# Three gated branch products and the output projection of a decoder layer, written as one program instead of four stages

**Profiler page.** The page is one execution under the profiler, slowest core; times in us unless marked ns, Lnnn a source line. Parts: engine busy times, 40 slices in busy tenths (PEclk is TensorE's granted clock), DMA queues, the critical chain, the costliest instruction groups (busy, mean ns, idle before and its releaser), DMA issues. The chain is left out here.

```text
span 2641.8 us, 39363 instructions
## 1 busy us (share of the span) xinstructions
PE 2549.9 (97%) x16007; PEld 2493.8 (94%) x16007; DVE 1242.7 (47%) x2241; ACT 559.2 (21%) x1049; POOL 119.5 (5%) x178
## 2 busy tenths in 40 slices
PE   7999999999999999998899899999999999999998
PEld 6999999999987799998899799999899999999998
DVE  6444444444463453443454533452644444444445
ACT  5111111111132232233322111232411111111102
POOL 0000000000020110001100100002000000000000
PEclk8999999999999999999999899999999999999999
DMA  4111111111004432112321320301211111111101
GB/s 164 43 38 47 48 48 48 48 48 48 32 1 152 151 105 69 49 45 73 114 109 56 123 86 20 140 32 48 80 48 48 48 48 48 48 48 48 48 0 73
DMA packets 107950, 169.44 MB, mean 64 GB/s; under 512 B 5053, under 2 KB 90301, under 8 KB 107480
## 3 DMA queue, kind: packets, MB, share of 16 engines
q1 hardware_dynamic: 95976, 123.56, 14.1%
q0 software_dynamic: 11888, 44.67, 5.2%
HBM read 146.65 MB, written 21.57 MB: 64 GB/s over the span
## 5 line engine op out<-in xcount | busy, mean ns | idle before, releaser
L437 PE MATMUL ps<-uh,stream_high 128*128 128x352 f32 (+1 forms) x2448 | 806.0, 329 | 21.4 <-DVEq L1837 11.0
L438 PE MATMUL ps<-uh,stream_low 128*128 128x352 f32 (+1 forms) x2448 | 793.2, 324 | 0.0
L439 PE MATMUL ps<-ul,stream_high 128*128 128x352 f32 (+1 forms) x2448 | 789.0, 322 | 0.0
L437 PEld LDWEIGHTS ps<-uh,stream_high 128*128 128x128 f32 x2448 | 469.3, 192 | 33.8 <-issue 23.1
L438 PEld LDWEIGHTS ps<-uh,stream_low 128*128 128x128 f32 x2448 | 468.7, 191 | 1.6 <-issue 1.0
L439 PEld LDWEIGHTS ps<-ul,stream_high 128*128 128x128 f32 x2448 | 469.0, 192 | 0.0
L437 PE MATMUL ps<-ffn_hid_h,ffn_d_h 128*128 128x352 f32 (+1 forms) x1056 | 339.9, 322 | 3.4 <-DVE x L627 3.3
L437 PE MATMUL ps<-uh,ffn_up_h 128*128 128x352 f32 (+1 forms) x1056 | 338.4, 320 | 2.3 <-DVE ffn_up_l L582 2.3
L438 PE MATMUL ps<-ffn_hid_h,ffn_d_l 128*128 128x352 f32 (+1 forms) x1056 | 340.1, 322 | 0.0
L439 PE MATMUL ps<-ffn_hid_l,ffn_d_h 128*128 128x352 f32 (+1 forms) x1056 | 338.5, 321 | 0.0
L438 PE MATMUL ps<-uh,ffn_up_l 128*128 128x352 f32 (+1 forms) x1056 | 337.6, 320 | 0.0
(11 more groups left out here) (302 smaller groups left out, 2466.6 us busy)
## 6 DMA issues: line engine op xcount, KB each, us to landing
stream_raw<-in_w_in SPq DMA_DIRECT2D x25, 1024.0 KB, 5.6
stream_raw<-in_w_gate SPq DMA_DIRECT2D x22, 1024.0 KB, 5.3
ffn_raw_up<-in_w_up SPq DMA_DIRECT2D x22, 1024.0 KB, 7.2
ffn_raw_d<-in_w_down SPq DMA_DIRECT2D x22, 1024.0 KB, 4.8
merge_b_cache<-in_cache_win_kv POOLq DMA_DIRECT2D x6, 1024.0 KB, 6.9
x_kept<-x POOLq DMA_DIRECT2D x1, 4128.0 KB, 19.1
x_again<-x_kept SPq DMA_DIRECT2D x1, 4128.0 KB, 14.0
load_tok<-in_x_prompt SPq DMA_DIRECT2D x8, 512.0 KB, 7.1
```

What stands on the lines that cost most here:

```text
L437: pe.matmul(out, w_high, a_high, start=first, stop=False)
L438: pe.matmul(out, w_low, a_high, start=False, stop=False)
L439: return pe.matmul(out, w_high, a_low, start=False, stop=last)
```

**Timings so far.**

| what | value |
|---|---|
| device time, median of 3 (lowest to highest) | 2643.64 us (2639.08 to 2645.03) |
| the profiled execution: its own time, its span | 2643.58 us, 2641.8 us |
| TensorE matmul (PE) busy, matmuls | 2549.9 us (97%), 16007 |
| VectorE (DVE) busy | 1242.7 us (47%) |
| ScalarE (ACT) busy | 559.2 us (21%) |
| GpSimd (POOL) busy | 119.5 us (5%) |
| mean granted TensorE clock | 0.978 of full speed |
| DMA, mean over the span | 64 GB/s |
| one cache load of 1024 KB (`merge_b_cache`), issue to landing | 6.9 us |

**Computes.**

```python
def ffn_half(x, g, wg, wu, wd):
    return x + 0.5 * swiglu(rms_norm(x, g), wg, wu, wd)

def mem_attend(qm, kv):                       # branch C, 4 heads, 256 memory rows
    ...
def pool_mixer(z_hist, z_new, pos0, w_pool_l, pool_scale_l):   # branch B, trailing means
    ...
def dilated_sample(q, kv_buf, k_new, v_new, bias_j, dil, window):   # branch A, one new token per sample
    ...
    scores = jnp.einsum('nthd,ntjhd->nhtj', q, kg,
                        preferred_element_type=jnp.float32) * (1.0 / math.sqrt(q.shape[-1]))
    logits = jnp.where(valid[None, None], scores + bias_j.T[None, :, None, :], NEG_INF)
    ...
def merge(a_out, b_out, c_out, gates, w_oa_l, w_ob_l, w_oc_l, w_out_l):
    m = (gates[:, :, 0] * (a_out @ w_oa_l) + gates[:, :, 1] * (b_out @ w_ob_l)
         + gates[:, :, 2] * (c_out @ w_oc_l))
    return m @ w_out_l

    def block(x, l, mix_fn):
        x = ffn_half(x, g_ffn1[l], w1_gate[l], w1_up[l], w1_down[l])
        u = rms_norm(x, g_mix[l])
        qkv, z, qm, gates = split_proj(u, w_in[l])
        a_out, b_out, c_out, states = mix_fn(qkv, z, qm)
        dt = x.dtype
        x = x + merge(a_out.astype(dt), b_out.astype(dt), c_out.astype(dt), gates,
                      w_oa[l], w_ob[l], w_oc[l], w_out[l])
        x = ffn_half(x, g_ffn2[l], w2_gate[l], w2_up[l], w2_down[l])
        return x, states
```

**Change tried.** The stages merge_c, merge_b, merge_a and mix_out become one stage, `blend`, with one block of instructions per engine: 24 steps (C, B, A, 8 each) without engines meeting in between, then the output projection. The pooling job runs in units 2 to 41 and the samples' attention from unit 42 on (6 units a step). A branch's input is loaded into the single buffer `late.low`, copied rounded to `late.high`, and subtracted in place; branches B and A load it after the last output products of the branch before have read the columns. The split of `mix` for the output projection is put into the last step. The samples' queries are no longer spread over partitions by TensorE through PSUM; they are written to DRAM and read back by 12 broadcasting DMAs into two slots. In front, each group's bias goes to a tile of its own, asked for at block 3 of the group before, the waits on stores are made slot by slot, and each group starts one unit later. Work tiles of the side jobs move into one shared region (`m.outer`), which later holds x.

```diff
-U_GROUP = [UNITS * PAIR_G[g + 1] + 1 for g in range(NG)]
+U_GROUP = [UNITS * PAIR_G[g + 1] + 2 for g in range(NG)]
...
+            groups[0].load_bias(gp)
             jobs.gpsimd(gp)
             for g in range(NG):
-                groups[g].gpsimd(gp)
+                groups[g].gpsimd(gp, groups[g + 1] if g + 1 < NG else None)
+            for g in range(NG):
+                groups[g].stores_over(gp)
...
-    def gpsimd(self, gp):
+    def load_bias(self, gp):
+        if self.prev:
+            gp.wait_ge(self.prev.bias_ready, 1)
         for i, h in enumerate(self.head_at):
             row = self.m.bias_rows[self.g, self.g * HG + h, :]
-            gp.dma_start(self.logit[:, i, :], bass.AP(row.tensor, row.offset, [[1, P], [1, 2 * P]])
+            gp.dma_start(self.bias_raw[:, i, :], bass.AP(row.tensor, row.offset, [[1, P], [1, 2 * P]])
                          ).then_inc(self.bias_in, 16)
+    def gpsimd(self, gp, then):
         for b in range(TB):
+            if b == 3 and then:
+                then.load_bias(gp)
...
+    def kv_over(self, engine, i):
+        n = sum(self.keeps[i::self.RING])
+        if n:
+            engine.wait_ge(self.kv_stored[i], 16 * self.parts * n)
+    def res_over(self, engine, i):
+        engine.wait_ge(self.res_stored[i], 16 * self.parts * (TB // self.RESULTS))
     def stores_over(self, engine):
         for i in range(self.RING):
-            n = sum(self.keeps[i::self.RING])
-            if n:
-                engine.wait_ge(self.kv_stored[i], 16 * self.parts * n)
+            self.kv_over(engine, i)
         for i in range(self.RESULTS):
-            engine.wait_ge(self.res_stored[i], 16 * self.parts * (TB // self.RESULTS))
+            self.res_over(engine, i)
     def copy_keys(self, act, b):
         act.wait_ge(self.kv_turned, b + 1)
-        if b == 0 and self.prev:
-            self.prev.stores_over(act)
+        if b < self.RING and self.prev:
+            self.prev.kv_over(act, b)
...
-            if self.prev:
-                self.prev.stores_over(dve)
...
-        dve.tensor_copy(self.bias[:, :, :], self.logit[:, :, ::-1]).then_inc(self.bias_ready, 1)
+        dve.tensor_copy(self.bias[:, :, :], self.bias_raw[:, :, ::-1]).then_inc(self.bias_ready, 1)
...
+        if b < self.RESULTS and self.prev:
+            self.prev.res_over(dve, b)
...
+BRANCHES = ((2, MH), (1, NPOOL), (0, 2))
+BRANCH_STEPS = KD
 SLOTS = 4
+LATE_STEP = SEQ // SLOTS
+U_POOL, U_SAMPLE = 2, 42
...
+class Late:
+    def __init__(self, st, m, sources):
+        self.m, self.sources = m, sources
+        kt = max(kt for _, kt in BRANCHES)
+        self.high = st.sbuf("late_h", [P, kt, T], F32R)
+        self.low = st.sbuf("late_l", [P, kt, T], F32R)
+        self.arrived = [st.sem(f"late_in{q}") for q in range(SLOTS)]
+        self.rounded = st.sem("late_high")
+        self.split = st.sem("late_split")
+        self.before = [sum((SLOTS + 1) * kt for _, kt in BRANCHES[:j]) for j in range(len(BRANCHES))]
+        self.loads = [sum(kt for _, kt in BRANCHES[:j + 1]) for j in range(len(BRANCHES))]
+    def columns(self, q):
+        return slice(q * LATE_STEP, (q + 1) * LATE_STEP) if q < SLOTS else slice(SEQ, T)
+    def last_chunk(self, q):
+        end = self.columns(q).stop
+        return next(c for c in range(NCH) if end <= CHUNKS[c][0] + CHUNKS[c][1])
+    def load(self, sp, j, o_done):
+        kt = BRANCHES[j][1]
+        for q in range(SLOTS):
+            if j:
+                sp.wait_ge(o_done, NCH * (BRANCH_STEPS * j - 1) + self.last_chunk(q) + 1)
+            if q == 0 and self.sources[j][2]:
+                sp.wait_ge(*self.sources[j][2])
+            sp.dma_start(self.low[:, 0:kt, self.columns(q)].bitcast(F32), self.sources[j][0][:, :, self.columns(q)]
+                         ).then_inc(self.arrived[q], 16)
+    def scalar(self, act, j, q, o_done):
+        kt = BRANCHES[j][1]
+        for k in range(kt):
+            out = self.high[:, k, self.columns(q)]
+            if q < SLOTS:
+                if k == 0:
+                    act.wait_ge(self.arrived[q], 16 * (j + 1))
+                src = self.low[:, k, self.columns(q)].bitcast(F32)
+            else:
+                if j and k == 0:
+                    act.wait_ge(o_done, NCH * BRANCH_STEPS * j)
+                if k == 0 and self.sources[j][3]:
+                    act.wait_ge(*self.sources[j][3])
+                src = self.sources[j][1][:, k, :]
+            act.activation(out, src, ACT.Copy).then_inc(self.rounded, 1)
+    def vector(self, dve, j, q):
+        kt = BRANCHES[j][1]
+        for k in range(kt):
+            dve.wait_ge(self.rounded, self.before[j] + q * kt + k + 1)
+            src = self.low[:, k, self.columns(q)].bitcast(F32) if q < SLOTS else self.sources[j][1][:, k, :]
+            dve.tensor_tensor(self.low[:, k, self.columns(q)], src, self.high[:, k, self.columns(q)].bitcast(F32),
+                              ALU.subtract).then_inc(self.split, 1)
+    def ready(self, pe, j, c):
+        q = next(q for q in range(SLOTS + 1) if self.columns(q).stop >= CHUNKS[c][0] + CHUNKS[c][1])
+        pe.wait_ge(self.split, self.before[j] + (q + 1) * BRANCHES[j][1])
...
+def blend(nc, m, i, o, w_in, w_o, w_out, next_norm, then):
+    with Stage(nc, "blend") as st:
+        most = max(kt for _, kt in BRANCHES)
+        spare = st.sbuf("raw_o", [P, T])
+        raw_o = spare[:, 0:most * 2 * P].rearrange("p (k f) -> p k f", k=most)
+        o_h = [st.sbuf(f"o_h{t}", [P, most, P], F32R) for t in range(2)]
+        o_l = [st.sbuf(f"o_l{t}", [P, most, P], F32R) for t in range(2)]
         gate = st.sbuf("gate", [P, NCH, CH])
-        side = side_job(st) if side_job else None
+        mix = st.sbuf("mix", [P, KD, T])
...
+        def sides(s, n):
+            u = s * units + n
+            jobs = []
+            if U_POOL <= u < U_SAMPLE:
+                jobs.append((pool, u - U_POOL))
+            if u >= U_SAMPLE:
+                jobs.append((samples, u - U_SAMPLE))
+            return jobs
...
+            late.load(sp, 0, o_done)
+            for p in range(1, pairs):
+                j, n = divmod(p, BRANCH_STEPS // 2)
+                stream.load(sp, base + p, w_in, GATE_COL + BRANCHES[j][0] * D + n * 2 * P)
+                if n == 1 and j:
+                    late.load(sp, j, o_done)
+                load_o(p)
+            for n in range(out_pairs):
+                stream.load(sp, base + pairs + n, w_out, n * 2 * P)
+            stream.load(sp, base + pairs + out_pairs, *then)
...
+            def gate_units(s):
+                t = s % 2
+                pe.wait_ge(stream.split, base * 2 + s + 1)
+                for c in range(NCH):
+                    pe.wait_ge(mixed, NCH * s + c + 1)
+                    for k in range(KD):
+                        last = product(pe, m.ps[:, c, width(c)], stream.high[t][:, k, :], stream.low[t][:, k, :],
+                                       m.uh[:, k, chunk(c)], m.ul[:, k, chunk(c)], k == 0, k == KD - 1)
+                    last.then_inc(gate_done, 1)
+                    for job, u in sides(s, c):
+                        job.tensor(pe, u)
+            def out_units(s):
+                t, j = s % 2, branch(s)
+                kt = BRANCHES[j][1]
+                pe.wait_ge(o_split, s + 1)
+                for c in range(NCH):
+                    if s % BRANCH_STEPS == 0:
+                        late.ready(pe, j, c)
+                    pe.wait_ge(scaled_sem, NCH * s + c + 1)
+                    for k in range(kt):
+                        last = product(pe, m.ps[:, c, width(c)], o_h[t][:, k, :], o_l[t][:, k, :],
+                                       late.high[:, k, chunk(c)], late.low[:, k, chunk(c)], k == 0, k == kt - 1)
+                    last.then_inc(o_done, 1)
+                    for job, u in sides(s, NCH + c):
+                        job.tensor(pe, u)
+            for s in range(steps):
+                gate_units(s)
+                out_units(s)
...
+            pe.wait_ge(samples.att_taken, 4)
...
+            def mix_parts(c, ks):
+                for k in ks:
+                    act.wait_ge(mixed, NCH * (steps - KD + k + 1) + c + 1)
+                    act.activation(m.uh[:, k, chunk(c)], mix[:, k, chunk(c)], ACT.Copy).then_inc(mix_high, 1)
+            def step(s):
+                j, first, last = branch(s), s % BRANCH_STEPS == 0, s == steps - 1
+                for c in range(NCH):
+                    if first and c < 2:
+                        for q in ((0, 1), (2, 3, SLOTS))[c]:
+                            late.scalar(act, j, q, o_done)
+                    act.wait_ge(scaled_sem, NCH * s + c + 1)
+                    act.activation(gate[:, c, width(c)], gate[:, c, width(c)], ACT.Sigmoid).then_inc(gated, 1)
+                    for job, u in sides(s, c):
+                        job.scalar(act, u)
+                    if last:
+                        mix_parts(c, range(KD - 1))
+                if last:
```

(218 more changed lines are left out.)

264 lines of the change are left out of this document (82 added, 182 removed).

**Effect.** New time over old: 0.9857, so faster.

| | before | after |
|---|---|---|
| device time, median (lowest to highest) | 2643.74 us (2639.08 to 2645.03) | 2607.01 us (2604.64 to 2608.53) |
| span of the profiled execution | 2641.8 us | 2606.8 us |
| TensorE matmuls: busy us, number | 2549.9, 16007 | 2523.9, 15959 |
| DMA issued by GpSimd (q0), MB | 44.67 | 52.07 |

The ratio is 0.9857, with a 95% interval of 0.9845 to 0.9868: 36.7 us faster by the medians. The forecast was 2601 us, in 2584 to 2618.

The account below looks back on a forecast made before the run. TensorE, its matmuls busy for 97% of the span, was taken as the bound: 29.6 us of idle time, 9 of its own work and 7 of clock, less 3 added, give 42.6 us, so about 2601 us, range 2584 to 2618.

Parts of the forecast that it names:

- Two of the three waits at stage entries, 5.6 us, and the 10.0 us for the samples' tokens go: TensorE's 11.0 us behind merge stages' entries keep only the first 5.4 us, ahead of blend; the 10.0 us token wait goes.
- The attention groups' two waits go, 9 us back: TensorE's two waits at attention groups, 10.7 us from late biases and stores, were expected to give 9 us back.
- Of the softmax's 3.3 us, 2 go: TensorE's 3.3 us of waiting in the samples' softmax were to shrink by 2 us.
- The input splits at the two branch changes cost 1 us each: Input splits at the two branch changes in the single stage were to add about 1 us each.
- The spread's matmuls cost 9 us of TensorE: 48 matmuls spreading the samples' queries, priced at 0.19 us each, were to leave TensorE, saving about 9 us.
- The broadcasts cost 1 us: The queries' broadcasts, now on VectorE's path, were to add 1 us.
- the strongest rival of the forecast: 12 broadcasts of 7 us run serially, 84 us against 33; TensorE loses 51 us, ending at 2652 us; slower given 0.03.
- The first gate scaling gives back 3 of 3.9 us: The first gate scaling, 3.9 us behind the whole input split, was to give back 3 us once interleaved.
- The 3.8 us ahead of the output projection stay: TensorE's 3.8 us there stay: banks are released only after the last blend, a weight split and mix's last part.
- The clock gives back 7 us: Slow clock after the token wait cost 4.5 us; with half as much again for other removed waits, 7 us return.
- added, 3 us: Costs added: input splits at two branch changes, about 1 us each, and the queries' broadcasts on VectorE's path, 1 us.

**Why the prediction was right, and which of its terms were wrong.**

The kernel became 36.7 us faster (ratio 0.9857); the forecast said 42.6, so the time lay in the range. The main cause is that TensorE, busy for 97% of the span, lost waits in two places, and each gave about half. In the profiled executions 17.1 us were won in front, ahead of the single stage, and 17.9 us from its first product on. In front, the earlier biases and slot-wise waits, alone, gave 12.3 us (2633.9 beside 2646.2). With the merge stages and the output projection written as one stage, and front's attention groups and the query spread as before, the kernel took 2617.2 us beside 2647.6, 28 to 30 us; by the traces 18.8 us of that came from the single stage and 10.8 us ahead of it, where that kernel, like the changed one, also has the samples' memory attention one unit (the products of one chunk) later. This last part stands in neither the description of the change nor the forecast, and it was never run alone. Moving the query spread from TensorE to DMA gave nothing that can be told from the noise: with the spread put back on TensorE the changed kernel took 2608.1 us, a ratio of 0.9859 (0.9838 to 0.9880) to the kernel before, against 0.9857.

Point by point:

- *Two of the three waits at stage entries, 5.6 us, and the 10.0 us for the samples' tokens go.* Right: with the single stage and the attention groups as before, one entry of 5.4 us was left and no wait for the tokens. Before, VectorE subtracted the pieces of branch B's input from 1461.4 to 1479.2 us and only then took the tokens; in the single stage the tokens were out by 1423.7 us, 23 us ahead of the first subtraction for branch B.
- *The attention groups' two waits go, 9 us back.* Right: 10.7 us went. The one that remains ahead of the first gates was held at 5.4 us in the forecast and came out at 9.1. The change starts the last group one unit of products later, so one unit less covers its last stores. With that unit alone put back the wait was 5.3 us again.
- *Of the softmax's 3.3 us, 2 go.* Wrong, it grew to 8.1 us. VectorE stands still until 96 scores have gone through DRAM and back, 14.4 us in place of 9.6. The forecast priced the wait without this transfer, which now has 1536 KB of weights issued 2 us behind it. With the softmax four units later the wait was gone and the kernel took 2597.6 us.
- *The input splits at the two branch changes cost 1 us each.* Wrong, the first alone held TensorE for 5.1 us, with the clock at 0.55 in the 10 us that followed. One buffer for all branches means that the input can be asked for only when the last products have read it, and it was then issued behind 1024 KB of weights: it kept ScalarE waiting for 11.8 us. With the input issued first that was 3.5 us, and the kernel took 2596.7 us. The order is not all of it: with the query spread back on TensorE and the order as it was, ScalarE's longest wait was 9.8 us and TensorE's 1.7.
- *The spread's matmuls cost 9 us of TensorE.* Mis-sized: putting them back added 15.8 us of work at full clock. I had priced each of 48 records at half its length, 0.19 us, since over the kernel a matmul takes half of its record (0.16 of 0.32 us). But these are plain fp32, 24 matmuls of two records each, with about 0.25 us from one record to the next (four records in 1.12 us) and some time at each switch. The Trainium skill, "FP8 and Floating Point Precision", section "TensorE Precision Notes", gives true fp32 as four passes through the array; 24 products of 256 columns at 2.4 GHz would be 10 us by it, an estimate. The trace shows more: 14.7 us busy, 12 groups of 1.12 us and what the first ones lost by the slow clock.
- *The broadcasts cost 1 us.* Wrong: with the spread put back, idle time fell by 13.9 us and slow-clock time by 2.7. TensorE's waits for the gate scalings fell from 8.6 to 1.9 us, that in the softmax from 8.1 to 5.3. The broadcasts stand on VectorE's path (four waits, 6.7 us), and the branch input landed later beside them (a median of 9.4 us from issue against 7.7). This is the strongest rival of the forecast at a smaller size: it foresaw 51 us lost to one-after-another broadcasts of 7 us each; with a median of 3.9 us and two in flight the loss only balanced the gain.
- *The first gate scaling gives back 3 of 3.9 us.* About right: from the start of the single stage to the end of branch C (1280 to 1440 us) TensorE no longer waits for a gate scaling.
- *The 3.8 us ahead of the output projection stay.* Too low, they became 5.8: VectorE subtracts eight parts of `mix`, seven of them of the last chunk (3.4 us in all), before it comes to the last blend and the release of the banks.
- *The clock gives back 7 us.* Near: slow-clock time fell from 42.7 to 33.8 us, most of it in front. The forecast counted 4.5 us for the 10 us at clock 0.55, but TensorE was busy for only 7.45 of them, which makes 3.4.

So the sum came out near partly by luck, by terms that cancel. The forecast had idle time falling by 26.6 us, own work by 9 and slow time by 7; in the traces idle time fell by 9.0, own work by 17.1 and slow time by 8.9. From the single stage's first product on, where the forecast had 17.6 us of idle time going, none went: the old waits did, and as much came new. The steps that failed are the short entry "added, 3 us" and the softmax's 2 us back: the transfers that the single stage puts on the path between two engines, or beside other loads, were priced as work of VectorE or not at all, and not as a wait for them to land. What made up for it, 17.1 us of own work against 9, was a matmul priced too low.

**What to carry to other kernels.**

Joining stages pays where the engine that sets the time waits at each seam, and it pays twice, since here the clock stood low for some us behind such waits. But what the seams hid comes out: look for each transfer that a following in-order engine needs (an input into a buffer just freed, a round trip through DRAM), take its time to landing from the profile, not its size, and put enough work between its issue and its use, or issue it ahead of the large loads that can wait. Moving work from the bounding engine to DMA is worth only what is left after the waits for it; put that one part back alone to see. And before a gain is put down to a stage, compare when the stage's first instruction starts in both traces: here about half of the gain lay ahead of it.

**What the runs showed of the hardware.**

Two things had not been expected. The same small store (three transfers of 0.1 KB) took 2.4 us to land in the median before and 4.7 us after, and the whole way of the scores out and back took 9.6 us beside DMA engines busy for 0.02 of the time and 14.4 us beside engines busy for 0.66. And a plain fp32 matmul of 8 rows and 256 columns left two records, which started about 0.25 us apart at full clock, where those of 128 rows and 352 columns, with split operands, left one record each and started 0.16 us apart.
